# Decoder layer on eight cores: weight buffers, stick-breaking tiles and memory's keys at new places, gates and mixing with tokens in the partitions

**Profile.** The page is one execution under the profiler, slowest core; times in us unless marked ns, Lnnn a source line. Parts: engine busy times, 40 slices in busy tenths (PEclk is TensorE's granted clock), DMA queues, the critical chain, the costliest instruction groups (busy, mean ns, idle before and its releaser), DMA issues.

```text
span 239.0 us, 3494 instructions; the slowest of 8 cores (233.6 to 239.0 us)
## 1 busy us (share of the span) xinstructions
PE 224.8 (94%) x1426; PEld 152.4 (64%) x1426; DVE 113.6 (48%) x189; ACT 80.7 (34%) x156; POOL 18.9 (8%) x37
## 2 busy tenths in 40 slices
PE   8979999999999999899999999999999999997563
PEld 8879879994378536879597967773333334664342
DVE  1679874802842984749919443304145324420001
ACT  4877646304303243539681222221201111100001
POOL 3000008990000000000000000000000000000000
PEclk9999999999999999999999999999999999999979
DMA  6999999999999999781999999999999999999931
GB/s 142 272 339 330 340 346 342 350 325 343 317 322 340 329 326 329 255 315 58 306 314 344 309 336 336 362 318 357 335 358 330 347 350 341 341 343 284 314 133 44
DMA packets 12111, 73.02 MB, mean 306 GB/s; under 512 B 1472, under 2 KB 2240, under 8 KB 4160
## 3 DMA queue, kind: packets, MB, share of 16 engines
q1 hardware_dynamic: 11952, 72.75, 91.3%
q10 hardware_dynamic: 144, 0.05, 0.2%
HBM read 72.54 MB, written 0.26 MB: 305 GB/s over the span
## 4 chain that ended last, share of the span: by engine, by line
PE 75%; DMA 18%; DVE 2%; ACT 1%; SPq 1%; issue 1%; DVEq 0%; ACTq 0%
PE ps L376 22%; DMA w_raw<-stream 14%; PE ps L349 10%; PE ps L350 9%; PE ps L351 9%; PE ps L387 6%; DMA x_t<-x 4%; PE ps L359 2%; PE ps L715 2%; PE ps L418 2%; PE ps L578 2%; PE ps L560 2%; PE ps L583 1%; PE ps L624 1%; PE ps L616 1%; PE ps L679 1%
## 5 line engine op out<-in xcount | busy, mean ns | idle before, releaser
L376 PE MATMUL ps<-w_raw,h_f 128*64 128x512 f32 (+1 forms) x192 | 39.7, 561 | 0.0
L715 PE MATMUL ps<-w_raw,f_t 128*64 128x256 f32 x176 | 21.6, 399 | 6.5 <-DMA w_raw<-stream 6.4
L376 PEld LDWEIGHTS ps<-w_raw,h_f 128*64 128x64 f32 x192 | 13.0, 137 | 21.3 <-issue 19.7
L991 DVE TENSOR_TENSOR w_lo<-w_raw,w_hi 128x336 fp32r<-128x336 f32 (+3 forms) x19 | 21.5, 1139 | 4.7 <-ACT w_hi L767 4.7
L715 PEld LDWEIGHTS ps<-w_raw,f_t 128*64 128x64 f32 x176 | 13.7, 144 | 13.9 <-issue 9.4
L349 PE MATMUL ps<-w_hi,h_hi 128*128 128x336 f32 x64 | 20.9, 327 | 1.4 <-DVE w_lo L991 1.4
L351 PE MATMUL ps<-w_hi,h_lo 128*128 128x336 f32 x64 | 20.3, 317 | 0.0
L350 PE MATMUL ps<-w_lo,h_hi 128*128 128x336 f32 x64 | 20.3, 317 | 0.0
L767 ACT ACTIVATE w_hi<-w_raw 128x336 fp32r<-128x336 f32 (+3 forms) x19 | 18.1, 970 | 0.0
L1244 DVE TENSOR_SCALAR f_s<-f_e 128x256 f32<-128x256 f32 (+1 forms) x6 | 1.7, 283 | 26.8 <-ACT f_e L935 26.8
L376 PE MATMUL ps<-w_raw,h_own 128*64 128x512 f32 x64 | 14.2, 596 | 0.0
(11 more groups left out here) (247 smaller groups left out, 401.6 us busy)
## 6 DMA issues: line engine op xcount, KB each, us to landing
w_raw<-stream SPq DMA_DIRECT2D x61, 1024.0 KB, 16.1
w_raw<-stream SPq DMA_DIRECT2D x2, 672.0 KB, 18.1
x_t<-x SPq DMA_DIRECT2D x4, 256.0 KB, 5.4
x_t<-x SPq DMA_DIRECT2D x2, 512.0 KB, 9.7
mem_t<-mem SPq DMA_DIRECT2D x1, 1024.0 KB, 23.8
w_raw<-stream SPq DMA_DIRECT2D x2, 512.0 KB, 32.4
w_raw<-stream SPq DMA_DIRECT2D x1, 768.0 KB, 27.8
w_raw<-stream SPq DMA_DIRECT2D x4, 168.0 KB, 5.8
```

The costliest lines, as they stand in the source:

```text
L376: last = pe.matmul(ps[bank][i * OWN:(i + 1) * OWN, 0:n], acts[:, k_first + kk, :], w[:, c:c + n], start=start and kk == 0, stop=stop and k ...
L715: return pe.matmul(ps[5 + part][side * OWN:(side + 1) * OWN, 0:256], f_t[:, first + kk, :], w_raw[SLOT[u]][:, c:c + 256], start=False, sto ...
L991: dve.tensor_tensor(w_lo[SLOT[u]][:, part], w_raw[SLOT[u]][:, part], fl(w_hi[HI_SLOT[s]][:, part]), ALU.subtract).then_inc(lo_ok, 1)
```

**Old kernel.**

| what | value |
|---|---|
| time, median of 2 runs | 239.85 us (239.5 to 240.2) |
| profiled execution: its own time | 240.71 us |
| its span on the slowest core (core 3) | 239.0 us, the other cores 233.6 to 236.6 us |
| TensorE busy | 224.8 us (94%) |
| VectorE, ScalarE, GpSimd busy | 113.6, 80.7, 18.9 us |
| moved by DMA | 73.02 MB, mean 306 GB/s |

**Reference program.**

```python
h = rms_norm(x, g_mix[l])
proj = h @ w_in[l]
c_q, c_kv, k_r, sb_q, sb_k, sb_v, gate_a, gate_b = jnp.split(proj, split_points, axis=-1)
...                                  # o_a: latent attention, 8 heads
...                                  # o_b: stick-breaking attention, 8 heads
merged = (jax.nn.sigmoid(gate_a + b_gate[l, 0]) * (o_a @ w_a_proj[l])
          + jax.nn.sigmoid(gate_b + b_gate[l, 1]) * (o_b @ w_b_proj[l]))
x = x + merged @ w_o[l]
hx = rms_norm(x, g_x[l])
mn = rms_norm(mem, g_mem[l])         # 256 memory tokens: keys xk and values xv
...                                  # cross attention, x = x + xo @ w_xo[l]
hf = rms_norm(x, g_ffn[l])
x = x + (jax.nn.silu(hf @ w_gate[l]) * (hf @ w_up[l])) @ w_down[l]
return rms_norm(x, g_final)
```

**Patch.** It assigns the stream's units to buffers anew and adds one buffer (19, over the high parts of split weights), so that 20 are in use. The buffer over `a0 + 24 KB` and the one at `a0 + 16 KB` (15 and 16) may be filled as soon as the second part of the stick-breaking keys is multiplied (unit 13); for that, `sp` moves to where `probs` was, `stick` to where `p_t` was, the sums and `o_lat` to small places of their own, and the memory's keys `xk` to `slot_h`. The first value unit and the first key unit of the stream (0 and 3) share buffer 8. Gates stay with the tokens in the partitions: their bias comes in as four rows of 512, is spread over the partitions by four matmuls of one row at the start, copied out by ScalarE, and added on VectorE as each gate leaves PSUM. The product with `w_a` is multiplied by its gate straight from PSUM, the product with `w_b` likewise and the two are added, and only the sum is turned. Of transposes this leaves out two groups of four (the gates) and two of two (the product with `w_a`). Warm-up matmuls go from 13 to 10.

```diff
...
-R_MIX, R_X, R_MEM, R_FFN, R_FINAL, R_BIAS, R_Q = 0, 8, 16, 24, 32, 40, 56
-R_FREQ, R_QI, R_KI, R_POS, R_FIRST, R_KV, R_END = 58, 90, 91, 95, 100, 101, 102
+R_MIX, R_X, R_MEM, R_FFN, R_FINAL, R_Q = 0, 8, 16, 24, 32, 40
+R_FREQ, R_QI, R_KI, R_POS, R_FIRST, R_KV, R_END = 42, 74, 75, 79, 84, 85, 86
...
-WARM = 13
+WARM = 10
...
 
 HI_SLOT = (0, 1, 0, 1, 0, 0, 0, 0, 0, 0)
 
-RING, S_X, S_M, S_H, S_SCORES, S_EARLY, S_MORE, S_HIGH, SLOTS = 7, 7, 8, 9, 10, 12, 14, 18, 19
-CYCLE = [2, 14, 15, 16, 17, 3, 4, 5, 6, 10, 11, 12, 13, 0, 1]
-SLOT = list(range(S_H)) + [0, 1, 2, 3, 4, S_HIGH, 5, 6, S_X, S_M] + list(range(RING)) + [S_X, 10, S_H, 11, 12, 13, 0, 1]
-SLOT += [CYCLE[n % len(CYCLE)] for n in range(U_END - len(SLOT))]
+RING, S_X, S_M, S_ROWS, S_SCORES, S_EARLY, S_KEYS, S_HIGH, S_HI, SLOTS = 7, 7, 8, 9, (10, 11), (12, 13), (15, 16), 18, 19, 20
+SLOT = [S_M, 1, 6, S_M, 4, 0, 3, 5, 2, S_M, S_X, 6, 4, S_HIGH, 0, 3, 1, S_M, 6, 5, 4, 2, S_X, 16, 0, 3, 15, 1, 11, 6, 10, 13, 12, 5, 4, 2, S_ROWS, 17]
+SLOT += [16, 14, 0, 15, 11, 1, 6, 3, 10, S_HI, 13, 5, 2, 12, 14, 16, 0, 15, S_ROWS, 10, 6, 3, 2, 17, 1, 0, 16, S_ROWS, 10]
 TURN = [SLOT[:u + 1].count(SLOT[u]) for u in range(U_END)]
...
-        m_a, m_t = sb("m_a", [P, KD, OWN]), sb("m_t", [P, KD, OWN])
+        m_a, m_t = sb("m_a", [P, S]), sb("m_t", [P, KD, OWN])
...
-        probs, p_t, stick, sp = (sb_at(n, [P, NT, S], F32, a0 + 8 * KB * i) for i, n in enumerate(("probs", "p_t", "stick", "sp")))
-        sp_after = [sb_at(f"sp_after{n}", [P, S], F32, a0 + 8 * KB + 2 * KB * n) for n in range(2)]
-        sp_lo = sb_at("sp_lo", [P, NT, S], F32R, a0 + 24 * KB)
-        after_lo = [sb_at(f"after_lo{n}", [P, S], F32R, a0 + 8 * KB + 2 * KB * n) for n in range(2)]
-        o_lat = sb_at("o_lat", [P, S], F32, a0 + 12 * KB)
-        xk, xv = sb_at("xk", [P, XH, MEM], F32, a0), sb_at("xv", [P, 2, S], F32, a0 + 4 * KB)
+        probs, p_t = (sb_at(n, [P, NT, S], F32, a0 + 8 * KB * i) for i, n in enumerate(("probs", "p_t")))
+        sp, stick = (sb_at(n, [P, NT, S], F32, a0 + 8 * KB * i) for i, n in enumerate(("sp", "stick")))
+        sp_lo = sb_at("sp_lo", [P, NT, S], F32R, a0)
+        sp_after = [sb_at(f"sp_after{n}", [P, S], F32, off) for n, off in enumerate((sums0, sums1))]
+        after_lo = [sb_at(f"after_lo{n}", [P, S], F32R, off) for n, off in enumerate((sums0, sums1))]
+        xk, xv = sb_at("xk", [P, XH, MEM], F32, slot_h), sb_at("xv", [P, 2, S], F32, a0)
...
-        spare = [slot_x, slot_m, slot_h, c0, c0 + 8 * KB, c0 + 16 * KB, b0, a0 + 8 * KB, a0 + 16 * KB, a0 + 24 * KB, b0 + 8 * KB,
-                 h0 + 8 * KB]
+        spare = [slot_x, slot_m, slot_rows, c0, c0 + 8 * KB, c0 + 16 * KB, b0, a0 + 8 * KB, a0 + 16 * KB, a0 + 24 * KB, b0 + 8 * KB,
+                 h0 + 8 * KB, h0]
...
-                elif SLOT[u] >= S_MORE:
-                    sp_q.wait_ge(pvb_mm, 2)
-                elif SLOT[u] >= S_EARLY:
+                elif SLOT[u] in S_KEYS:
+                    sp_q.wait_ge(unit_done, U_SBK2 + 1)
+                elif SLOT[u] in S_SCORES:
+                    sp_q.wait_ge(s_min_ok, PAIRS)
+                elif SLOT[u] in S_EARLY:
                     sp_q.wait_ge(uv_mm, 1)
                     sp_q.wait_ge(z_ok, NT)
-                elif SLOT[u] >= S_SCORES:
-                    sp_q.wait_ge(s_min_ok, PAIRS)
-                elif SLOT[u] == S_H:
-                    sp_q.wait_ge(unit_done, U_XK + 1)
+                elif SLOT[u] == S_ROWS:
+                    sp_q.wait_ge(w_mm, NT)
+                elif SLOT[u] == S_HI:
+                    sp_q.wait_ge(unit_done, U_XV2 + 1)
+                elif SLOT[u] > S_X:
+                    sp_q.wait_ge(pvb_mm, 2)
...
+            pe.wait_ge(bias_in, 16)
+            for g in range(2):
+                for side in range(2):
+                    last = pe.matmul(ps[5 + g][side * OWN:(side + 1) * OWN, :], ones[0:1, 0:OWN], b_gate[:, 2 * g + side, :], start=True, stop=True)
+                last.then_inc(bias_mm, 1)
             values(0, True)
             values(1, True)
...
-            pe.wait_ge(sbq_ok, 2)
-            pe.wait_ge(g_row_ok, 1)
-            flip(7, dve_row[2], 4).then_inc(g_mm, 1)
...
-            pe.wait_ge(g_bias_ok, 1)
-            pe.wait_ge(g_row_ok, 2)
-            flip(7, dve_row[2], 4).then_inc(g_mm, 1)
-
-            pe.wait_ge(pt_act_ok, 2)
-            pe.wait_ge(pt_dve_ok, 2)
+            pe.wait_ge(g_ok, 2)
             for t in range(NT):
+                pe.wait_ge(pt_act_ok if t < 2 else pt_dve_ok, t % 2 + 1)
                 last = pe.matmul(ps[5][:, :], cn[:, t, :], p_t[:, t, :], start=t == 0, stop=t == NT - 1)
             last.then_inc(o_lat_mm, 1)
 
+            pe.wait_ge(sbq_ok, 2)
...
-            pe.wait_ge(xv_ok, 1)
...
             values_product(0, 3, range(PAIRS))
             pe.wait_ge(a_ok, 2)
             values_product(1, 2, range(PAIRS))
-            flip_part(1, 0, 7)
-            flip_part(1, 1, 5)
             for pairs in ((0, 1), (2, 3)):
                 for n, t in ((2, 1), (3, 0)):
                     pe.wait_ge(a_ok, n + 1)
                     last = values_product(n, t, pairs)
                 last.then_inc(pvb_mm, 1)
             two_units(U_B, ob_t, lambda j: (ob_ok, 2 * j + 2), (0, 1), 0, True, lambda: None)
-            pe.wait_ge(m_a_ok, 2)
             mem_keys(8, 5, 0, 10)
-            flip_part(2, 0, 7)
-            flip_part(2, 1, 6)
+            pe.wait_ge(xv_ok, 1)
+            flip_part(1, 0, 7)
+            flip_part(1, 1, 6)
             mem_keys(8, 5, 10, 6)
...
-            act.wait_ge(pool_const, 1)
+            act.wait_ge(bias_mm, 2)
+            act.activation(sig[:, 0, :], ps[5][:, :], ACT.Copy).then_inc(bias_ok, 1)
+            act.activation(sig[:, 1, :], ps[6][:, :], ACT.Copy).then_inc(bias_ok, 1)
             split_hi(2, 0)
             split_hi(2, 1)
...
-                act.wait_ge(g_bias_ok, g + 1)
-                act.activation(sig[:, KD * g:KD * (g + 1), :], sig[:, KD * g:KD * (g + 1), :], ACT.Exp, scale=-1.0).then_inc(g_exp_ok, 1)
+                act.wait_ge(g_ok, g + 1)
+                act.activation(sig[:, g, :], sig[:, g, :], ACT.Exp, scale=-1.0).then_inc(g_exp_ok, 1)
...
+            gate_exp(1)
...
-                if n == 1:
-                    act.wait_ge(unit_done, U_A + 2)
-                    for i in range(2):
-                        c = slice(i * 256, (i + 1) * 256)
-                        act.activation(act_row[0][:, c], ps[4][:, c], ACT.Copy).then_inc(row_ok, 1)
             split_hi(8)
-            gate_exp(1)
...
-            rows_out(1, U_B + 1, (0, 1))
+            for i in range(2):
+                act.wait_ge(comb_mm, i + 1)
+                act.activation(m_t[:, 4 * i:4 * i + 4, :], cut((7, 6)[i], 4), ACT.Copy).then_inc(m_ok, 1)
...
-                dve.tensor_scalar(dve_row[2][:, :], ps[4 + g][:, :], rs_own[:, :], None, ALU.mult).then_inc(g_row_ok, 1)
-
-            def gate_bias(g):
-                dve.wait_ge(g_mm, g + 1)
-                dve.tensor_tensor(sig[:, KD * g:KD * (g + 1), :], cut(7, KD), gain(R_BIAS + KD * g, KD), ALU.add).then_inc(g_bias_ok, 1)
+                dve.wait_ge(bias_ok, g + 1)
+                dve.scalar_tensor_tensor(out=sig[:, g, :], in0=ps[4 + g][:, :], scalar=rs_own[:, :], in1=sig[:, g, :],
+                                         op0=ALU.mult, op1=ALU.add).then_inc(g_ok, 1)
...
-            gate_bias(0)
...
-            gate_bias(1)
...
-            dve.wait_ge(unit_done, U_XV + 1)
-            dve.tensor_copy(xv[:, :, 0:256], ps[7][:, :].rearrange("p (t n) -> p t n", t=2)).then_inc(xv_ok, 1)
...
-            for i, f in halves(1):
-                dve.tensor_tensor(m_a[:, f, :], cut((7, 5)[i], 4), sig[:, f, :], ALU.mult).then_inc(m_a_ok, 1)
+            sigmoid(1)
+            dve.wait_ge(unit_done, U_A + 2)
+            dve.wait_ge(w_mm, NT)
+            dve.tensor_tensor(m_a[:, :], ps[4][:, :], sig[:, 0, :], ALU.mult).then_inc(m_a_ok, 1)
+            dve.wait_ge(unit_done, U_XV + 1)
+            dve.tensor_copy(xv[:, :, 0:256], ps[7][:, :].rearrange("p (t n) -> p t n", t=2)).then_inc(xv_ok, 1)
...
             split_lo(8)
-            sigmoid(1)
-            dve.wait_ge(m_a_ok, 2)
-            for i, f in halves(2):
-                steps.link(dve.tensor_tensor(m_t[:, f, :], cut((7, 6)[i], 4), sig[:, KD + 4 * i:KD + 4 * i + 4, :], ALU.mult))
-                dve.tensor_tensor(m_t[:, f, :], m_t[:, f, :], m_a[:, f, :], ALU.add).then_inc(m_ok, 1)
+            dve.wait_ge(m_a_ok, 1)
+            for i in range(2):
+                c = slice(i * 256, (i + 1) * 256)
+                if i:
+                    dve.wait_ge(unit_done, U_B + 2)
+                else:
+                    dve.wait_ge(left_mm, 1)
+                steps.link(dve.tensor_tensor(act_row[0][:, c], ps[i][:, 0:256], sig[:, 1, c], ALU.mult))
+                dve.tensor_tensor(act_row[0][:, c], act_row[0][:, c], m_a[:, c], ALU.add).then_inc(row_ok, 1)
             split_lo(9)
...
```

(45 more changed lines are left out.)

**Effect.** Run time went down by 1.3%.

The changed kernel took 235.97 us (median of 9 executions, 234.9 to 237.9), the kernel before 238.96 us on the same chip (9 executions, 238.3 to 240.3, among them the two of the table before). The ratio is 0.987, with a 95% interval of 0.983 to 0.991: 3.1 us less (0.013 x 239). The profiled execution took 234.89 us and is at the fast end of its kind, so its spans, 228.8 to 233.2 us, look a little better than the median. The profiled execution of the kernel before, 240.71 us, lies above its kind. So the two traces are 5.8 us apart, where the times are 3.1 apart, and differences between them tell where time went rather than how much.

A forecast was written before the change was run, and what follows sets the result against it. It took the weight stream to set the end, with TensorE nearly always busy. Terms 4.3 - 2 + 1 = 3.3 us, raised to 4.5 in case pauses are shorter than counted, gave 235.4 us, range 231.5 to 239.0.

The forecast's parts named there:

- the stream sets the end: End of the kernel: the last unit's products start only when that unit has landed, after waits of 1.7 and 3.1 us.
- removed TensorE work counts only through earlier releases: On TensorE: left out transposes save at most 2 us, counting only through earlier releases, already in the stream's 1.2 us.
- the first of the two pauses: Around the attentions: the queue's 7.0 us standstill for the score tiles no longer pauses the stream.
- the second, when the queue waits for the stick-breaking scores: Around the attentions: the wait holds unit 31 instead of 30, at about 108.5 not 109.8 us, queue dry some 3 us.
- The count: Stream up to the attentions: 3.1 us per unit (1.05 MB at 340 GB/s), releases where the trace has them.
- the start: Start of the stream: unit 3 now waits for unit 0, about 1 us dry, a loss.
- a late buffer in the feed-forward layer: Feed-forward layer: a buffer is handed back late, perhaps 1 us lost.
- TensorE's clock at the end: Last products on TensorE: may regain about 1 us of clock.
- The sum of the terms: Whole kernel: 4.3 - 2 + 1 = 3.3 us gained, from stream, losses at start and feed-forward layer, and clock.
- the 1.2 us laid on top of the sum: Whole kernel: some more gain if the pauses are shorter than counted, taking the forecast from 3.3 to 4.5 us.
- the pause gave back: Around the attentions: filling the pauses puts the stream 3.1 + 1.2 = 4.3 us ahead.

**Why the prediction was close, and where it missed.**

The main cause of the 3.1 us is the stream of weights: its pause around the attentions was filled. The stream set the end before and it sets it after. Before, the DMA engines stood idle for some 6 of the 25 us around the attentions (busy share 0.76 on the mean of the cores at 95 to 120 us); after, for 1 us (0.96). In the profiled executions, which are further apart than the times, the products of the last weights start 4.6 us sooner on the mean of the cores. That the stream sets the end is shown by two variants of the changed kernel, both on one chip where the kernel before took 240.45 us. With 8.8 us of loads left out it took 235.22 us, 0.977 of the time before. With 7 us of TensorE's work left out it took 238.67 us, 0.993 of it, which is no less than the changed kernel's 0.987. TensorE stands close behind: in the changed kernel it waits only 0.6 to 1.9 us in all for the last units.

Two parts of the change fill the pause, and each was run alone. Buffers and tiles at their new places with the old gates took 0.992 of the time before, with the pause gone (share 0.98 on the mean of cores 4 to 7). The new gates and mixing with the old buffers took 0.993. In that kernel TensorE needs 15.8 us from the latent attention's scores to the stick-breaking scores, where it needed 17.1, so the stream's wait for the latter is 1.3 us shorter. That this is what its 1.7 us come from is argued. Together the two parts give 0.987.

Step by step:

- It said that the stream sets the end and that removed TensorE work counts only through earlier releases. The first is right, by the two variants above. The second is right in its first half: with 7 us of TensorE's work left out in the feed-forward layer, after the releases that matter, nothing was gained. The steady rate while all eight cores stream is 328 to 341 GB/s between 120 and 210 us, in the traces of all kernels that load everything, with the DMA engines' busy share at 0.99 to 1.00. The Trainium skill ("Perfetto Trace Analysis", section Engine Utilization) puts a core's share of memory bandwidth at 358 GB/s when both cores of a pair use it; the traces stay 5 to 8% below that.
- It said that the first of the two pauses, at 95 to 100 us, goes away. Right: the share there is 0.96 to 1.02, where it was 0.71 to 1.01. It said that the second, when the queue waits for the stick-breaking scores, would still leave the stream dry for 3 us. Wrong: at 107 to 115 us the stream lost 0.8 us on the mean of the cores and 1.6 us at most. The count used 3.1 us per unit, from 340 GB/s. The changed kernel's stream ran at 333 to 336 GB/s between 25 and 125 us, which puts it some 1.5 us behind the count after 30 units, and the start had already cost it 2.4 us; so much of the wait was covered. That sum is argued from rates, not tested.
- It sized the start at 1 us, because unit 3 (the first weights of the stick-breaking keys) now waits in the queue until unit 0 (the first of the values) is used up in the same buffer. This is the term that was most wrong. The DMA engines lost 2.4 us there on the mean of the cores and 6.1 us on the slowest (share 0.24 over 8 us). Two things meet. In two variants with the shared buffer but no bias products the loss was 1.0 and 1.1 us on the mean of the cores and 2.5 us at most, about as sized. With the bias products but separate buffers, old or new, there was none at the start (share 0.98 to 1.04), though in the new ones three cores lost 1.8 to 2.8 us later, at 40 to 45 us. The forecast had no term for the four one-row bias products that now run first: they took 1.9 us, and 3.7 us on the slowest core, and in five of eight cores the first value products after them took 0.48 us each instead of 0.32. So unit 0 was used up late. (All kernels with the bias products also have 10 warm-up matmuls, all without them 13; the two were not run apart.)
- It put 1 us on a late buffer in the feed-forward layer. That loss did not come: share 0.99 to 1.00 from 120 to 210 us.
- It put 1 us on TensorE's clock at the end. The last 32 products took 3.67 us instead of 4.97 on the slowest core. But only that core had them slow before (3.67 to 3.86 us on the six others), so this is a gain in one core of one execution, and whether it is part of the 3.1 us is not shown.

The sum of the terms was 3.3 us and the time fell by 3.1; the 1.2 us laid on top of the sum to get 235.4 us were not there. That the sum came so close is partly luck. On the mean of the cores the pause gave back 4.9 us, where 4.3 were forecast, the start took 2.4 us, where 1 was forecast, and the feed-forward layer took nothing, where 1 was forecast. The three errors nearly cancel.

The metric takes the slowest core, and part of the gain may have stayed there. The slowest core's span was 3.0 us above the mean of the cores in the changed kernel. On the other two chips it was 1.4 and 1.7 us above in the kernel before; on the changed kernel's own chip only one execution before shows it, with 3.4 us. On one of those chips the distance was 1.4 us with bias products and old buffers, 1.8 and 2.2 us with the shared buffer and no bias products, and 2.0 us with bias products and unit 0 in a buffer of its own; on the other, in the two variants that have both bias products and the shared buffer, it was 2.9 and 3.0 us. With unit 0 in its own buffer the time (0.984 of before, interval 0.979 to 0.989) is not clearly better than the change's 0.987. Open is how much of the bias products' cost reaches the end by itself: without them, and with unit 0 and unit 3 still sharing, the kernel took 0.9905 of the time before. Both repairs together were not run, nor was the changed kernel run on the experiments' chips.

**What to carry to other kernels.**

Where one queue streams weights and its sum is near the span, count the idle microseconds of the DMA engines before anything else: each one that is not made up can show at the end, and each wait of the queue matters only if the buffers ahead of it run out. Early releases, by moving tiles or by letting the engine reach the releasing step sooner, were worth more here than work left out (2.0 us for the moved tiles alone, nothing for 7 us of products). A buffer shared by two of the first units makes the stream hang on how fast TensorE starts, which differs by core, and the metric takes the worst core.

**What the runs showed of the hardware that I had not expected.**

Small products ahead of the first real ones can be dear. The eight records of the bias products (one row of 64 columns against 512) took 1.93 us on most cores and 3.68 us on some, and in five of eight cores of the changed kernel value products after them took 0.48 us each instead of 0.32. In the profiled execution the granted clock reads 1.00 through this stretch although the durations are longer, so the clock column of the first microseconds should be checked against the durations. In a variant of the changed kernel that leaves out most of three of the feed-forward layer's units, and starts like the changed kernel, core 1 shows it openly. The stretches; behind the length stand the busy time and records of TensorE, its weight loads, VectorE, ScalarE and GpSimd, then the granted clock, the DMA share and GB/s:

```profile
2.00:6.00 4.00, 4.00 (x22) 3.59 (x23) 1.73 (x3) 2.84 (x5) 1.24 (x4) 1.00 0.90 186
6.00:10.00 4.00, 4.00 (x20) 2.49 (x16) 0.74 (x2) 1.87 (x4) 0.00 (x0) 0.83 0.89 283
10.00:14.00 4.00, 3.32 (x13) 3.30 (x13) 3.63 (x8) 3.71 (x8) 0.00 (x0) 0.50 1.02 329
14.00:18.00 4.00, 4.00 (x23) 4.00 (x22) 3.93 (x7) 4.00 (x9) 0.00 (x0) 0.82 0.43 139
18.00:22.00 4.00, 4.00 (x28) 4.00 (x27) 3.89 (x8) 2.69 (x6) 0.00 (x0) 1.00 0.24 63
```

A granted clock of 0.50 is the lower of its two levels, 1.2 GHz, after the short products, and the stream behind it was mostly empty: a share of 0.43, then of 0.24. Whether the short products are the reason for the lower clock was not tested by itself. In the traces without them almost every value product takes about 0.32 us from the start, but these kernels also have 13 warm-up matmuls where the others have 10.

At the other end, waits for the stream can cost twice. In the changed kernel with unit 0 in its own buffer, core 2 waited 1.15 and 2.00 us ahead of its last products, and the last 32 took 5.36 us instead of 3.67:

```profile
219.29 1.95 PE L720 MATMUL ps<-w_raw,f_t 128*64 128x256 f32 x16 [1.15 <-DMA w_raw<-stream]
223.24 5.36 PE L720 MATMUL ps<-w_raw,f_t 128*64 128x256 f32 x32 [2.00 <-DMA w_raw<-stream]
```

The granted clock of that core was 1.00 up to 223 us, with TensorE busy for 3.2 of 4 and then 2.0 of 4 us, and 0.72 from 223 to 229 us. So TensorE that comes early while the stream sets the end can lose 1.7 us again at the very end. The Trainium skill ("TensorE: Matmul & The Clock Gate", section HAM oscillation) describes products that run at the lower clock after a wait for DMA; the trace agrees, here with 2.00 us of wait and 1.7 us lost. It does not happen each time: with the bias products left out one core's last 32 took 5.36 us behind a wait of 2.54 us, but with the new gates and the old buffers one core's took 3.67 us behind a wait of 2.23 us.
